# A streaming encoder step: the pooling mixer inside the MLP's block, and RWKV's key products in one block

## What was changed

Pooling. The pooling stages vanish as stages of their own; `pool_head` gives each engine a piece of work at the head of the following MLP's block. The order of operations is reversed: `X * gain` is split and multiplied by the group matrices first, with tokens as output rows (128 + 128 + a tail of 32 sample rows and 15 history rows). The copy out of PSUM applies the norm's factor per token, and a second product with a constant band matrix per group (means minus identity, float32) does the pooling and turns the result back into channels by tokens. The squares are summed on GpSimd, then by one-column products. Before pool1 the weights' split, the first four tiles and half of the projections move into mlp2's end. For pool0 the weights' split moves into the input stage, as do the first chunk loads.

RWKV. The first two blocks become one. The key norm, the modulation, the decays and the bonus are interleaved with the last projection; the norm's sums come before it. Both GpSimd products move to VectorE, squares of the keys move from ACT to VectorE, the modulation from VectorE to ACT.

```diff
+    def finish_pe(pe, stage):                      # end of the MLP before
+        if after[stage].startswith("pool"):
+            pe.wait_ge(S["residual"].sem, S["residual"].at(1))
+            pool_turn_history(pe)
+            pe.wait_ge(S["pool_w_lo"].sem, S["pool_w_lo"].at(1))
+            pe.wait_ge(S["pre_lo"].sem, S["pre_lo"].at(HALF))
+            pool_project(pe, 0, 0)
+            pool_project(pe, 0, 1)
@@ finish_act / finish_dve, between the early tiles and make_hi / make_lo(end)
+        if after[stage].startswith("pool"):
+            pool_weights_hi(act)
+        if after[stage].startswith("pool"):
+            pool_weights_lo(dve)
+    def pool_project(pe, pair, t):
+        for g in (2 * pair, 2 * pair + 1):
+            for k in range(2):
...
+                out = PS[0:n, 4 * pair + t, g % 2 * 256:g % 2 * 256 + 256]
+                nc.tensor.matmul(out, hi, pool_w_r[:, c, :], start=k == 0, stop=False)
+                nc.tensor.matmul(out, hi, pool_w_rest[:, c, :], start=False, stop=False)
+                mm = nc.tensor.matmul(out, lo, pool_w_r[:, c, :], start=False, stop=k == 1)
...
+        def sp(sp):                                # heads of the MLP's block
+            if halved:
+                pool_load_band(sp)
+            sp.wait_ge(rows_out.sem, rows_out.at(1))
...                                                 # four stores of state rows
+        def pool(pool):
+            nc.gpsimd.tensor_tensor(diag[:, :, :], ident..., vecs..., ALU.mult)
...
+            pool_add_squares(pool, 1)
+        def act(act):
+            nc.scalar.activation(tail_r[:, :, DEC:LAST], turned_history(), ACT.Copy)
+            split_hi(act, stage, left, pool_hi)
+            square_tiles(act, left, S["pool_sq"])
...
+            make_hi(act, a, early=True)
+            make_hi(act, a + 1, early=True)
+            act.wait_ge(rms.sem, rms.at(1))
...                                                 # three roots, then from PSUM:
+            nc.scalar.activation(mixed[:, 0, 0:512], PS[:, 0, :], ACT.Copy, scale=rstd[:, 0:1])
...
+        def dve(dve):
...
+            split_lo(dve, stage, left, pool_hi, pool_lo)
...
+            make_lo(dve, a, early=True)
+            make_lo(dve, a + 1, early=True)
+            dve.wait_ge(sums.sem, sums.at(1))
...                                                 # mean square, reciprocal, three copies
+            to_residual(dve, range(HALF))
+        def pe(pe):
...
+            pool_project(pe, 1, 0)
+            pool_project(pe, 1, 1)
+            pe.wait_ge(S["pool_added"].sem, S["pool_added"].at(2))
...                                                 # five one-column sums
+            pool_project(pe, 0, 2)
+            pool_project(pe, 1, 2)
...                                                 # eight state-row products
+            for c in range(C):
...
+                nc.tensor.matmul(PS[:, c, P:SEQ], mixed[:, 1, f], pool_band[:, g, P + HIST:2 * P + HIST], ...)
+                nc.tensor.matmul(PS[:, c, 0:P], mixed[:, 0, f], pool_band[:, g, 0:P], ...)
+                nc.tensor.matmul(PS[:, c, P:P + HIST], mixed[:, 0, f], pool_band[:, g, P:P + HIST], ...)
+                nc.tensor.matmul(PS[:, c, SEQ:T], mixed[0:LAST, 2, f], pool_band[0:LAST, g, 2 * P + HIST:BAND], ...)
@@ rwkv, TensorE
-                            pe.wait_ge(lora_out.sem, lora_out.at(3 + g))
+                            pe.wait_ge(*((lora_out.sem, lora_out.at(4)), (key_scaled.sem, key_scaled.at(2)))[g])
...                                                 # after each chunk of p 2, g 0: spread half the norms
+                            if s == 1:              # between the lora products
+                                pe.wait_ge(key_squares.sem, key_squares.at(2))
...                                                 # eight head sums; lora product s 3 waits for key_inverse
@@ rwkv, VectorE, from chunk a0 + 7 on
+                make_lo(dve, a0 + 7)
+                key_parts(0)
+                make_lo(dve, a0 + 8)
+                key_parts(1)
+                scans(0)
+                dve.wait_ge(key_sums.sem, key_sums.at(1))
...                                                 # maximum and reciprocal -> key_inverse
+                scans(1)
+                make_lo(dve, a0 + 9)
...
+                scale_keys(0)
...                                                 # k * modulation, eight bonus tiles
+                make_lo(dve, a0 + 10)
+                scale_keys(1)
...                                                 # decay copy, ar[:, 0]
+                make_lo(dve, a0 + 11)
...                                                 # five products, two bonuses, one product
-                nc.gpsimd.tensor_tensor(k[:, :, :], k[:, :, :], shrunk[:, :, :], ALU.mult)
-                nc.gpsimd.tensor_tensor(t2..., k..., LAST_DECAY, ALU.mult)
```

More of the change, by code:

```diff
@@ L38 @@
 HIST = 15
+BAND = 2 * P + HIST + DEC
+LAST = DEC + HIST
 HEADS, DH = 8, 128
@@ L376, in build @@
     SPLIT["attn"] = ("ln1_g", 1, x_hi, x_lo)
+    for j in range(2):
+        SPLIT[f"pool{j}"] = ("ln1_g", 3 * j, x_hi, x_lo)
     after = dict(zip(STAGES, STAGES[1:]))
@@ L424, in start_pool, with start_dve @@
             .then_inc(S["added"].sem, 1)
-    def start_dve(dve, stage, a):
-        split_lo(dve, stage, range(HALF if half_split[stage] else 0, C), S["xhi_ready"], S["xlo_ready"])
+    def start_dve(dve, stage, a, between=None):
+        split_lo(dve, stage, range(HALF if half_split[stage] else 0, C), S["xhi_ready"], S["xlo_ready"], between)
         make_lo(dve, a)
@@ L466, in finish_act @@
             split_hi(act, after[stage], range(HALF), S["pre_hi"])
-            square_tiles(act, range(HALF))
+            square_tiles(act, range(HALF), S["pool_sq"] if after[stage].startswith("pool") else None)
+        if after[stage].startswith("pool"):
+            pool_weights_hi(act)
         if after[stage] == "rwkv":
@@ L530, in _ @@
                         r0, n = r0 + here, n - here
+                if after["input"].startswith("pool"):
+                    pool_weights_hi(act)
             @block.tensor
@@ L623, in _ @@
             def _(dve):
-                start_dve(dve, stage, a)
+                if head:
+                    head["dve"](dve)
+                start_dve(dve, stage, a, head and head["between"])
                 def lo(it, j):
@@ L692, in _ @@
                         mm.then_inc(chunk_used, 1)
+                finish_pe(pe, stage)
+        if head:
+            head["close"]()
         start_close(stage)
@@ L1611, in _ @@
                                       4 * g, half == 0, half == 1).then_inc(chunk_used, 1)
+                            if p == 2 and g == 0:
+                                if half == 0:
+                                    pe.wait_ge(load3.sem, load3.at(96))
+                                    pe.wait_ge(key_root.sem, key_root.at(1))
+                                    pe.wait_ge(lora_out.sem, lora_out.at(3))
+                                else:
+                                    pe.wait_ge(key_scaled.sem, key_scaled.at(1))
+                                for m in range(4):
+                                    mm = nc.tensor.matmul(PS[:, 4 + m, 0:T], from_head[0:HN, 4 * half + m, :], norm_inv,
+                                                          start=True, stop=True)
+                                mm.then_inc(key_spread.sem, 1)
                     if p == 0:
@@ new lines, in _ @@
+                act.wait_ge(key_inverse.sem, key_inverse.at(1))
+                nc.scalar.activation(norm_inv, norm_inv, ACT.Sqrt).then_inc(key_root.sem, 1)
+                act.wait_ge(lora_out.sem, lora_out.at(4))
+                act.wait_ge(modulated.sem, modulated.at(1))
+                for c in range(C):
+                    ins = nc.scalar.activation(modulation[:, c, :], rate[:, c, :], ACT.Identity, bias=one_less[:, c:c + 1],
+                                               scale=vec("rwkv_k_a", 0, c))
```

627 lines of the change are left out of this document (341 added, 286 removed).

## The computation

```
kk = k * k_k;  kk = kk * rsqrt(max(sum over its head of kk*kk, 1e-24))
k  = k * (1 + (a - 1) * k_a);  b = kk * a
state = state * w_t + (state . -kk_t) b_t + v_t k_t      (per head and token)
bonus = sum over the head of (r * k * r_k) * v
```

## Where the time went without the edit

| | |
|---|---|
| median of 3 runs | 1432.1 us (1428.35 to 1433.97) |
| the profiled execution: time | 1435.61 us |
| its span, first to last instruction | 1433.7 us |
| TensorE busy, matmuls | 1288.3 us (90%), 11,080 instructions |
| TensorE busy, weight loads (overlapping) | 1224.9 us (85%) |
| VectorE, ScalarE, GpSimd busy | 834.0 (58%), 505.9 (35%), 53.7 us (4%) |
| granted TensorE clock, mean | 0.937 |

### Its profile

One profiled execution on the slowest core, in us unless ns is written; L12 is line 12 of the kernel. 1 busy time (PEld: TensorE's weight loads), 2 busy tenths in 40 slices (PEclk: granted clock), 3 DMA queues, 4 the chain that ended last, 5 costly groups with the idle time before them and its releaser, 6 DMA issues. The chain is left out here.

```text
span 1433.7 us, 24897 instructions
## 1 busy us (share of the span) xinstructions
PE 1288.3 (90%) x11080; PEld 1224.9 (85%) x11080; DVE 834.0 (58%) x892; ACT 505.9 (35%) x535; POOL 53.7 (4%) x43
## 2 busy tenths in 40 slices
PE   4799999999799999959995688799999966999998
PEld 2699999976699999949884587699999965999998
DVE  4766633678656663368566763656663347666333
ACT  2443422533343342324353223243332324343332
POOL 0100000100010000000003100010000001000000
PEclk9899999998799999989996696899999988999998
DMA  5254544523034554542420000144544522454430
GB/s 189 65 172 152 174 161 163 173 87 99 30 118 157 166 171 153 176 147 89 138 89 21 11 2 6 43 149 152 171 165 159 176 91 62 147 175 152 171 118 34
DMA packets 98912, 174.67 MB, mean 122 GB/s; under 512 B 11700, under 2 KB 19020, under 8 KB 98822
## 3 DMA queue, kind: packets, MB, share of 16 engines
q1 hardware_dynamic: 98500, 173.22, 37.0%
q10 hardware_dynamic: 322, 0.10, 0.0%
HBM read 170.98 MB, written 2.33 MB: 121 GB/s over the span
## 5 line engine op out<-in xcount | busy, mean ns | idle before, releaser
L302 DVE TENSOR_TENSOR w_lo<-raw,w_hi 128x2048 fp32r<-128x2048 f32 (+1 forms) x104 | 238.0, 2288 | 311.7 <-ACT w_hi L288 311.4
L317 PE MATMUL PS<-mlp_x_hi,w_hi 128*128 128x288 f32 x1024 | 306.6, 299 | 12.3 <-DVE mlp_x_lo L390 7.1
L288 ACT ACTIVATE w_hi<-raw 128x2048 fp32r<-128x2048 f32 (+1 forms) x104 | 197.7, 1901 | 333.6 <-PE PS L319 331.7
L318 PE MATMUL PS<-mlp_x_hi,w_lo 128*128 128x288 f32 x1024 | 304.0, 297 | 0.0
L317 PE MATMUL PS<-ff_hi,w_hi 128*128 128x288 f32 x1024 | 303.4, 296 | 0.0
L319 PE MATMUL PS<-mlp_x_lo,w_hi 128*128 128x288 f32 x1024 | 303.0, 296 | 0.0
L318 PE MATMUL PS<-ff_hi,w_lo 128*128 128x288 f32 x1024 | 302.5, 295 | 0.0
L319 PE MATMUL PS<-ff_lo,w_hi 128*128 128x288 f32 x1024 | 301.5, 294 | 0.0
L317 PEld LDWEIGHTS PS<-mlp_x_hi,w_hi 128*128 128x128 f32 x1024 | 193.4, 189 | 15.2 <-issue 11.3
L319 PEld LDWEIGHTS PS<-mlp_x_lo,w_hi 128*128 128x128 f32 x1024 | 194.4, 190 | 0.0
L318 PEld LDWEIGHTS PS<-mlp_x_hi,w_lo 128*128 128x128 f32 x1024 | 193.7, 189 | 0.2
(11 more groups left out here) (433 smaller groups left out, 1464.3 us busy)
## 6 DMA issues: line engine op xcount, KB each, us to landing
raw<-in_w_up SPq DMA_DIRECT2D x64, 1024.0 KB, 5.4
raw<-in_w_down SPq DMA_DIRECT2D x64, 1024.0 KB, 5.0
raw<-in_attn_w_in SPq DMA_DIRECT2D x6, 1024.0 KB, 6.2
raw<-in_attn_w_out SPq DMA_DIRECT2D x4, 1024.0 KB, 5.3
raw<-in_rwkv_w_r SPq DMA_DIRECT2D x4, 1024.0 KB, 5.1
raw<-in_rwkv_w_k SPq DMA_DIRECT2D x4, 1024.0 KB, 5.6
raw<-in_rwkv_w_v SPq DMA_DIRECT2D x4, 1024.0 KB, 5.5
raw<-in_rwkv_w_o SPq DMA_DIRECT2D x4, 1024.0 KB, 5.0
```

Of the source, the lines that this page charges most:

```text
L288: nc.scalar.activation(w_hi[:, n % SPLITS, :, 0:width], raw[:, n % RAWS, :, 0:width], ACT.Copy) \
L302: nc.vector.tensor_tensor(w_lo[:, n % SPLITS, :, 0:width], raw[:, n % RAWS, :, 0:width], w_hi[:, n % SPLITS, :, 0:width].bitcast(F32), ALU ...
L317: nc.tensor.matmul(out, hi, rhs_hi(k), start=first and k == 0, stop=False)
L318: nc.tensor.matmul(out, lo, rhs_hi(k), start=False, stop=False)
```

## A guess before measuring

TensorE bounds the kernel, so time can come only from its idle or slow stretches. Gains 13.8 + 18.0 + 3 + 12 = 46.8 us take 1435.6 to 1388.8; with the profiled run 3.5 over the median, 1385 us, range 1373 to 1403.

## On the chip

Change in run time: -2.6%.

The changed kernel takes 1394.82 us (median of four runs, 1393.13 to 1395.36), the kernel before 1432.44 beside it (1428.35 to 1433.97): a ratio of 0.974, 95% interval 0.9718 to 0.9762. The forecast was 1385, with a range of 1373 to 1403. In a second series of five runs the same kernel took 1391.1 (1390.02 to 1395.22) against 1436.34, a ratio of 0.9689 (0.9672 to 0.9707). So the gain is 37.6 us in one series and 45.2 in the other, where 46.8 were forecast; the two profiled executions differ by 41.2 (1435.61 and 1394.39), their spans by 41.1. Why the two series differ by 7.6 us in the gain no run shows; the account by stretches is that of the two profiled executions.

A forecast was written before the change was run, and what follows sets the result against it.

The forecast's parts named there:

- The first pooling stage: Stage before the first MLP: a new chain in its place starts the MLP at 43.5, 13.8 us earlier.
- rival C: Heads held by GpSimd excluding VectorE's rests: up to 17 us worse, half overlapping, 1393; inside the forecast's own range (0.62).
- the mark set for being wrong: One sign against the prediction: a head needing more than 30 us.
- the bands: Band products on TensorE in both heads: 0.8 us a tile, between 0.54 and 0.91, 6.4 us for eight.
- the allowance of 1 us: First head: 1 us added for hand-offs before the MLP starts at 43.5.
- The second stage: Second pooling stage, partly moved before the preceding MLP's end: next MLP starts at 1189.3 in place of 1207.3, 18.0 us earlier.
- Spells at the MLP starts: Both MLPs behind pooling start after dense bands: two half-clock spells of 1.65 us less, say 3 us.
- RWKV: Merged RWKV blocks: end 13.6 us earlier, counted as 12 for a possible half-clock spell before chunk 3.
- B: RWKV's chain is tighter: both TensorE pauses bring half clock, some 5 us of hand-offs, merge gives 2 us; 1395, chance 0.13.
- A: Half clock through the heads' tail, rows and bands: some 9 us a head, 1403; chance 0.13.
- D: Heads need as long as the old stages: 1417, or 1429 if RWKV gains nothing either; chance 0.03.
- E: Slower: MLP main products lose the clock, 0.135 us more each; 1485 at half an MLP, chance 0.04.

The follow-up runs named there:

- the rests between: Changed kernel with VectorE's two MLP weight rests moved: one right behind GpSimd's last sum, one between VectorE's scalings; 1387.7 us, changed kernel beside it 1391.1.
- the kernel with the weight rest moved: Changed kernel with VectorE's rest of the pooling weights moved from the input stage to the start of the first head; 1389.53 us, changed kernel beside it 1391.1.
- all together: Changed kernel with the rests between, the pooling weights' rest in the head, and ScalarE's squares of a half right behind its splits; 1388.43 us, ratio 0.9665.
- the doubled product: Kernel with the rests between, with the 15-column product of each tile's bands done twice; 1399.36 us, one run.

## Afterwards

### Why the prediction came out as it did

The range held the time and the direction was right; the forecast time was 9.8 us too low in the first series and 6.1 in the second, the forecast gain 9.2 and 1.6 too high. The MLPs' first products came at 49.98 and 1169.0 us, where near 43 and 1162 were named. By its own steps:

- **The first pooling stage, 13.8 forecast, 7.3 measured.** The step that failed is "GpSimd is through with the squares' sums at 29.9" next to "VectorE's second weight rest 31.5": both were priced as if alone. They hold each other, as rival C said, and the mark set for being wrong, a head of more than 30 us, was passed (17.5 to 49.98). The sums' products on TensorE end 3.5 us late (34.9, forecast 31.4); tail and rows take 6.2 us, not 4.7, since the clock falls in the pause: 1.5; the bands are 2.4 longer; the allowance of 1 us was not needed. 3.5 + 1.5 + 2.4 - 1 = 6.4 of the 6.5 missing. With the rests between, the first two are gone and the MLP starts at 44.3, against 43.5 forecast: the bands alone are late, by 2.4 us, less the allowance of 1 and 0.7 by which they begin early (35.4, forecast 36.1).
- **The bands, 0.8 a tile forecast, 1.105 measured**, over the upper bound of 0.91: a mis-sized term. That bound gave each of the four products two passes of 0.114 us, 0.23 in all. By their starts in the rows below, the second and the third keep to that with 0.22; the first takes 0.32, and the last, with 47 rows and 32 columns, 0.33. In the kernel without the 15-column product each of the other three takes 0.32 or 0.33, which is why a tile lost only 0.13 us there. What makes a product take 0.32 and not 0.22 is not shown. Over both heads 4.9 us; the allowances of 1 and 2 us, meant for hand-offs, happened to cover 3 of them, which is luck.

```profile
41.14 0.49 PE L734 MATMUL PS<-pool_band,pool_mixed 128*128 128x128 f32 x2
41.46 0.39 PE L736 MATMUL PS<-pool_band,pool_mixed 128*128 128x128 f32 x2
41.69 0.29 PE L737 MATMUL PS<-pool_band,pool_mixed 128*128 128x15 f32 x2
41.91 0.41 PE L739 MATMUL PS<-pool_band,pool_mixed 47*128 47x32 f32 x2
42.24 0.49 PE L734 MATMUL PS<-pool_band,pool_mixed 128*128 128x128 f32 x2
```

- **The second stage, 18.0 forecast, 16.2 measured.** The addition's delay was 2.6 (2.5 forecast). From its end to the MLP 23.6 us against 22.0: up to the state rows 14.8 against 13.6, bands 8.8 against 6.4, the allowance of 2 unused. That VectorE's four rests took 2.92 us beside GpSimd's gain diagonals (1.80 for four elsewhere) and a cast 1.40 beside its sums (0.29 in the first head) is read from the rows below. It was not tested by itself, but other runs have the same instructions: in the first head of the kernel with the weight rest moved, eight such rests took 6.69 us with GpSimd at work (3.58 in the changed kernel) and the cast 1.42 beside the sums; with all together, where the sums had ended, the cast took 0.30.

```profile
1145.83 1.90 POOL L633 TENSOR_TENSOR gain_diag<-fixed,vecs 128x1024 f32<-128x1024 f32 x1
...
1146.41 2.92 DVE L417 SCALAR_TENSOR_TENSOR x_lo<-X,vecs,x_hi 128x288 fp32r<-128x288 f32 x4
...
1149.05 5.24 POOL L573 TENSOR_TENSOR squares<-squares 128x576 f32<-128x576 f32 x3 [1.33 <-ACT squares L422]
...
1149.36 1.40 DVE L679 CAST pool_tail_lo<-x_lo 128x256 fp32r<-128x256 f32 x1
```

- **Spells at the MLP starts, 3 forecast, 3.5 measured.** Right, though nearer to failing than the prediction knew (the doubled product).
- **RWKV, 12 forecast, 12.8 measured.** The last projection starts 14.6 us behind the k projection's end (8.0 before): 6.6 lost, 6.7 forecast. TensorE idles 2.2 us before the third chunk (2.7), VectorE's products are all 2.56 where the earlier trace rows had 6.31.
- **Rivals.** C is what happened, inside its price. B came in part: both of TensorE's pauses in RWKV (1.8 us before the last projection, 2.2 before its third chunk) were followed by some 3 us at a clock of 0.50 (721.8 to 724.8 and 742.4 to 745.3), where the sum had one such spell; but the hand-offs were as counted. A did not happen at the bands of the changed kernel; its price was 9 us a head, and the doubled product, which brings it about, cost 6.0 and 7.8. Its ground was misread: within the 10.4 us of the earlier trace rows TensorE had no pauses to speak of, being busy for 10.35; an idle stretch of 1.4 us lay before them. D and E are excluded by the heads' gain and the MLPs' clock of 1.00. E's price of 0.135 us a product was too high too: in the kernel before, main products start 0.24 us apart at half clock (58.15 to 61.03) and 0.133 at full, 0.11 more.

### What to carry to other kernels

When work moves into a stage where VectorE and GpSimd both read SBUF, price it as one queue: write down which instructions of the two can meet, and place VectorE's free-standing pieces where GpSimd is idle; a piece that is merely pushed back can meet GpSimd's next piece, so look at both places. Price narrow products one by one, not by their columns. Take the gain of a change from fixed landmarks around it, since an unchanged stage may differ by 3 us from one execution of the same kernel to the next.

### What the runs showed of the hardware

- VectorE and GpSimd hold each other whole instructions long, and the one that starts second waits: GpSimd's five sums 9.29 us beside two rests and 5.47 without them, its diagonals 3.91 and 1.90, a VectorE copy of 72 columns 3.86 and 0.23. The Trainium skill (SBUF — State Buffer, Who interferes with whom) has this for two SBUF inputs, and for copies and casts where they run in a mode with two ports; the trace agrees, with the copy and the cast as its numbers. On the path to the MLP, of 8.5 us that could have been held in a head, the first lost 5.7, the fall of the clock included.
- A TensorE that is never idle can still lose its clock: eight more products of 15 columns took it from 1.00 to 0.50 (from 2.4 to 1.2 GHz) in the bands, where the same bands without them stayed at 1.00, as in all 18 other heads. The kernel before shows that it can stay low in the same way: from 755.6 to 766.0 TensorE was busy for 10.35 of 10.4 us at a clock of 0.60, from 758 on at 0.50; there 1.4 us of idle lay before. One product more per tile cost 11.7 us in time (1399.36, one run, against a median of 1387.7 from another series) for 3.6 us of work. How little the head can bear was not tried further.
